# Reciprocals of attention denominators on VectorE in place of ScalarE, in a hybrid decoder layer

**Profile.** One profiled execution on the slowest core, in us unless ns is written; L12 is line 12 of the kernel. 1 busy time (PEld: TensorE's weight loads), 2 busy tenths in 40 slices (PEclk: granted clock), 3 DMA queues, 4 the chain that ended last, 5 costly groups with the idle time before them and its releaser, 6 DMA issues.

```text
span 1837.1 us, 35701 instructions; the slowest of 8 cores (1816.0 to 1837.1 us)
## 1 busy us (share of the span) xinstructions
PE 1678.8 (91%) x11208; PEld 790.5 (43%) x11208; DVE 1135.7 (62%) x1502; ACT 848.3 (46%) x1537; POOL 230.6 (13%) x477
## 2 busy tenths in 40 slices
PE   3997998878778899999999999999999999999995
PEld 1442444434545444444444444444444444444342
DVE  2873454656554556488388478558658828837746
ACT  3521234435876555255265355345435515525522
POOL 2432210000110101101001001000110100100002
PEclk9998999989897999999999999999999999999997
DMA  9696867666876454866956767676776695688501
GB/s 277 112 130 125 136 142 152 136 151 132 172 142 194 126 196 136 267 194 188 280 157 212 246 196 224 202 218 223 210 229 219 161 278 160 207 256 263 159 1 46
DMA packets 253907, 333.12 MB, mean 181 GB/s; under 512 B 111392, under 2 KB 139296, under 8 KB 252256
## 3 DMA queue, kind: packets, MB, share of 16 engines
q1 hardware_dynamic: 229632, 290.51, 52.6%
q0 software_dynamic: 11360, 33.00, 12.6%
q10 hardware_dynamic: 12736, 7.34, 1.4%
HBM read 318.03 MB, written 51.77 MB: 201 GB/s over the span
## 4 chain that ended last, share of the span: by engine, by line
PE 70%; DMA 10%; DVE 6%; issue 6%; ACT 5%; SPq 2%; POOL 1%; DVEq 0%; ACTq 0%; POOLq 0%
PE ps L739 29%; PE ps L750 12%; PE ps L665 6%; PE ps L713 6%; DMA tape<-wch 5%; PE ps L484 3%; PE ps L568 2%; PE ps L763 2%; PE ps L480 2%; PE ps L588 2%; PE ps L629 2%; PE ps L609 1%; PE ps L723 1%; DMA ring<-tape 1%; DVE CC L1213 1%
## 5 line engine op out<-in xcount | busy, mean ns | idle before, releaser
L739 PE MATMUL ps<-CC,ring 128*128 128x512 bf16 x2816 | 631.2, 382 | 19.5 <-DVE gT L1346 9.2
L739 PEld LDWEIGHTS ps<-CC,ring 128*128 128x128 bf16 x2816 | 275.4, 98 | 361.4 <-issue 38.9
L750 PE MATMUL ps<-ring,gT 128*128 128x512 bf16 x1232 | 267.5, 379 | 1.7 <-DMA ring<-tape 1.7
L1017 ACT ACTIVATE cacc<-cacc 128x512 f32<-128x512 f32 x176 | 110.9, 630 | 313.5 <-DVE cacc L1329 313.5
L1326 DVE SCALAR_TENSOR_TENSOR cacc<-abuf,cwb,cacc 128x512 f32<-128x512 f32 x176 | 131.8, 749 | 111.5 <-ACT cacc L1010 111.3
L923 ACT ACTIVATE junk<-x,mvr 128x1024 bf16<-128x1024 f32 x96 | 109.5, 1141 | 173.5 <-POOL mvr L1464 173.5
L750 PEld LDWEIGHTS ps<-ring,gT 128*128 128x128 bf16 x1232 | 120.3, 98 | 147.9 <-issue 4.0
L1346 DVE TENSOR_TENSOR gT<-cacc,ps 128x512 bf16<-128x512 f32 x176 | 120.5, 684 | 72.4 <-ACT cacc L1017 64.7
L948 ACT ACTIVATE PT<-ps 128x1024 bf16<-128x1024 f32 (+1 forms) x124 | 122.4, 1012 | 72.2 <-PE ps L568 71.8
L1007 ACT COPY abuf<-ps 128x512 f32<-128x512 f32 x176 | 101.9, 579 | 101.6 <-PE ps L739 101.6
L1272 DVE SCALAR_TENSOR_TENSOR x<-x,ps 128x1024 f32<-128x1024 f32 x32 | 38.0, 1219 | 173.5 <-PE ps L750 154.2
(11 more groups left out here) (142 smaller groups left out, 1931.8 us busy)
## 6 DMA issues: line engine op xcount, KB each, us to landing
ring<-tape SPq DMA_DIRECT2D x597, 256.0 KB, 4.2
wog<-tape SPq DMA_DIRECT2D x112, 256.0 KB, 6.0
tape<-wch POOLq DMA_DIRECT2D x84, 256.0 KB, 5.8
x<-x SPq DMA_DIRECT2D x32, 512.0 KB, 4.5
out<-x SPq DMA_DIRECT2D x32, 512.0 KB, 3.6
stage<-xT SPq DMA_DIRECT2D x14, 512.0 KB, 14.8
CC<-tape SPq DMA_DIRECT2D x22, 256.0 KB, 4.1
qkscr<-qst SPq DMA_DIRECT2D x40, 128.0 KB, 4.1
```

Of the source, the lines that this page charges most:

```text
L739: ins = pe.matmul(ps[:, 2 * half + f % 2, :], lhsT=ring[m % NR][:, 128 * kc:128 * (kc + 1)], rhs=CC[:, kc, 512 * w:512 * (w + 1)], start=( ...
L750: ins = pe.matmul(ps[:, down_bank(tt) + hf, :], lhsT=gT[:, f, 128 * tt:128 * (tt + 1)], rhs=ring[m % NR][:, 512 * hf:512 * (hf + 1)], star ...
```

**Starting point.**

- time, median of 3 runs: 1847.91 us (lowest 1842.6)
- profiled execution: 1839.14 us, slowest core's span 1837.1 us
- PE (TensorE) busy: 1678.8 us, 91%
- DVE (VectorE) busy: 1135.7 us, 62%
- ACT (ScalarE) busy: 848.3 us, 46%
- POOL (GpSimd) busy: 230.6 us, 13%
- chain that ended last: PE 70%, DMA 10%, DVE 6%, issue 6%, ACT 5%

**Task.**

```python
D_MODEL, BATCH, SEQ, HEAD_DIM = 1024, 8, 4096, 64       # 8 attention heads, 8 gMLP groups
DILATIONS = ((128, 1), (512, 4), (2048, 16))            # (window, dilation), causal
...
        h = x @ w_in[i]                                 # q, k, v, u, z
...
        q = _partial_rope(q, positions).astype(jnp.float32)
        k = _partial_rope(k, positions).astype(jnp.float32)
        attn = _dilated_attention(q, k, v.astype(jnp.float32)).astype(x.dtype).reshape(b, s, D_ATTN)
        gm = _chunked_gmlp(u, z, ln_z_g[i], ln_z_b[i], w_s[i], b_s[i])
        mix = jnp.concatenate([attn, gm], axis=-1) @ w_o[i]
        x = _layernorm(ALPHA * x + mix, ln1_g[i], ln1_b[i])
        a = _causal_dwconv(x @ w_ff_a[i], conv_w[i], conv_b[i])
        ff = (jax.nn.gelu(a, approximate=False) * (x @ w_ff_b[i])) @ w_ff_down[i]
        x = _layernorm(ALPHA * x + ff, ln2_g[i], ln2_b[i])
        gate = jax.nn.sigmoid(x @ w_ple_gate[i] + b_ple_gate[i])
        ple = gate * (p[i] @ w_ple_in[i])
        x = _layernorm(ALPHA * x + ple, ln3_g[i], ln3_b[i])
```

**Change tried.** ScalarE's two instructions per window, ln(d) out of PSUM and exp(-ln(d)) in SBUF, go. VectorE computes 1/d from PSUM into the same buffer, just ahead of the product that uses it. The semaphore that lets TensorE overwrite the denominators (`s_ln`) is now raised by VectorE's reciprocal.

```diff
--- before.py
+++ after.py
@@ -948,23 +948,10 @@
             act.activation(out=p_tile(q), in_=ps[:, 2 * (q % 2):2 * (q % 2) + 2, 0:128 * len(g["blk"])].rearrange(
                 "p a (b c) -> p a b c", c=128), func=AF.Exp, scale=0.125).then_inc(s_exp, 1)
 
-        def recip(q):
-            win = WIN[q]
-            r = rc[win % 2]
-            if win >= 2:
-                act.wait_ge(s_norm, win - 1)
-            act.wait_ge(s_acc, win + 1)
-            act.activation(out=r[:], in_=ps[:, DEN, :], func=AF.Ln).then_inc(s_ln, 1)
-            act.wait_ge(s_ln, win + 1)
-            act.activation(out=r[:], in_=r[:], func=AF.Exp, scale=-1.0).then_inc(s_rc, 1)
-
         for q in range(NG + 3):
             if q < NG:
                 exp(q)
 
-            for lag in (2, 3):
-                if q - lag in WIN and (lag == 2) == single(q - lag):
-                    recip(q - lag)
             if q in EARLY_SQ:
                 squares(0, 0, EARLY_SQ[q])
 
@@ -1209,7 +1196,9 @@
         def attn_out(q):
             win = WIN[q]
             hp, w = win // 4 % 4, 4 * (win // 16) + win % 4
-            dve.wait_ge(s_rc, win + 1)
+            dve.wait_ge(s_acc, win + 1)
+            dve.reciprocal(out=rc[win % 2][:], in_=ps[:, DEN, :]).then_inc(s_ln, 1)
+            dve.wait_ge(s_ln, win + 1)
             dve.tensor_tensor(out=CC[:, hp, 512 * w:512 * (w + 1)].rearrange("p (q r) -> p q r", r=16),
                               in0=ps[:, num_bank(win), :].rearrange("p (r q) -> p q r", r=16),
                               in1=rc[win % 2][:].rearrange("p (r q) -> p q r", r=16), op=ALU.mult).then_inc(s_norm, 1)
```

**Outcome.** The kernel now needs 4.2% more time.

The changed kernel takes 1921.51 us (median; lowest 1917.41) against 1845.26 us (lowest 1839.6) for the kernel before: ratio 1.042, 95% interval 1.0389 to 1.0451, or 76 us slower. The forecast was 1,919 us.

A forecast was written before the change was run, and what follows sets the result against it. It took TensorE's wait for the division to bound twenty windows and VectorE's work the other twelve: 44 + 19 us, plus 8 for held-up masks and clock, 71 on 1,848, gives 1,919 us; 8 in 10 between 1,868 and 1,965.

The forecast's parts named there:

- The price of the reciprocal: Reciprocal of 128x512 from PSUM on VectorE, per window: an iterated divide of five to eight passes, reckoned at 3.6 us.
- the strongest other side: All windows: reciprocal takes one pass, 0.7 us; some 20 us less in all, 1,828 us; no chance of its own given.
- The wait in the twenty windows with one bank for numerators: First half's sixteen windows and last four: TensorE waits for the division, 2.2 us more on the path each, 44 us.
- held-up masks and the lower clock: Attention windows: masks held up behind the reciprocal and a lower granted clock after longer waits, 8 us together.
- Work held up behind the reciprocal: Masks held up behind the reciprocal on VectorE; no size alone, within 8 us shared with the lower granted clock.
- The twelve windows with two banks: Windows alternating two banks: VectorE needs 8.8 us against a period of 7.2, 1.6 more each, 19 us.

**Why the prediction was right in its total, and where its terms were off.**

The change moved 1/denominator of each attention window (32 windows, 128x512) from two ScalarE instructions to one VectorE reciprocal ahead of the product of numerators and reciprocal. It made the kernel 76 us slower, 1845.3 to 1921.5 us. The main cause is the length of that reciprocal, 3.35 us against 1.4 us for the way through ScalarE. With a 0.68 us copy in the reciprocal's place and all else the same, the windows took 291.5 us from product to product (three stretches, mean of cores 4 to 7), where the changed kernel took 366.7 and the kernel before 294.9, so the whole loss went away.

**The price of the reciprocal: right.** No row before had one. The forecast took it that a divide occupies the pipe for five to eight passes, and reckoned 3.6 us from one-pass rows (0.53 us per pass of 512 elements, 0.2 fixed). Measured: 3,351 ns, from PSUM or SBUF alike, which is six passes by that reckoning. The Trainium skill, VectorE: DVE Perf Modes, section "Walkthrough: the 8-slice pipeline in each mode", tells of an iterative divide with a repeat count of 8. That the divide is iterated agrees with the measured length; eight full passes would by the same reckoning be an estimated 4.4 us, and the measurement decides. The number of passes was a choice within a wide range, so that 3.6 came so near is in part luck. Had the reciprocal taken one pass, the strongest other side, the kernel would have been no slower, as the copy shows, though the copy did not show the 20 us of gain that the forecast gave this case.

**The wait in the twenty windows with one bank for numerators: right, a little too large.** The forecast was 2.2 us more per window and 44 in all. In the trace TensorE's idle time before a window's numerators went from 2.45 to 4.50 us, 2.05 more. Over the two stretches of these windows its waits for the product grew by 35.8 us (mean of cores 4 to 7), 2.0 in each of 18 turns. But the stretches grew by 61 us, and by 61 again when only these twenty windows were changed.

**The term that was sized wrong is the clock's.** The forecast gave held-up masks and the lower clock 8 us together. After 4.50 us of idling the next 106 matmuls took 5.77 us at a mean granted clock of 0.70, part of them at 1.2 GHz; after 2.45 us they had taken 4.39 at 1.00. That is 1.4 us per window on the path, beside 2.05 us of longer wait, and the two make up the 3.44 us by which the window grew. Over the two stretches TensorE was busy 23.3 us longer (mean of cores 4 to 7; 28 on core 7) for nearly the same matmuls. That the clock is a cause and no mere companion is shown by a run in which TensorE repeated some of the interleaved projections in the wait: windows 0 to 15 took 8 us less with 96 matmuls more, the clock at 0.92 instead of 0.84. How much of the 23 us would come back at full clock no run shows beyond these 8.

**Work held up behind the reciprocal: real, and the smaller part.** With the old way kept and an unneeded reciprocal behind the product, the single-bank stretches took 16 us more, where the change takes 61. So a quarter to three tenths can come from VectorE's in-order queue alone; the rest needs the reciprocal between the sums and the product. The parts of queue, wait and clock overlap and are not to be added up.

**The twelve windows with two banks: VectorE's work on the path was right, the term twice too large.** The forecast had VectorE's own work (six masks, product and reciprocal) set a period of 8.8 us in place of 7.2, 19 us in all. The average period is 97.8 / 11 = 8.9 us, but that it agrees is luck: no kind of window has it. From the product of window 16 to that of window 23, with six masks each, the period is 10.0 us (8.2 before), of which VectorE works 8.1 and mostly waits for ScalarE's exponentials in the rest. In the last four turns there are four masks each, and the period is 7.0 us (7.4 before). The 7.2 us was the period of an undisturbed window with six masks; some windows waited for other things (13.9, 9.2 and 10.8 us on core 7), and the slower kernel does not show these (9.9, 7.2 and 6.8). So the first seven turns lost 12.4 us, the last four gained 1.8, and the term was 10.6 us, not 19. That VectorE's work is on the path was tested against its rival, the denominators' bank, on which TensorE is seen to wait 17.1 us: with the bank released early by a copy of 0.68 us that wait went, TensorE waited 23.1 us for masks instead, and the stretch grew by 6.7 us, nearly the length of the copies.

The total, 1,919 against 1,921.5 us, is partly luck. The clock took 23 us where it and the masks had 8 together; the wait was 8 us too large, and the twelve windows were 8 us too large. The three stretches lost 71.8 us in all, against the forecast's 71. Of the 9.7 us by which the first product came later (mean of cores 4 to 7), all but the 2 us of the longer reciprocal remain unexplained.

**What to carry to other kernels.**

Price an instruction by its own row; a reciprocal is not a one-pass VectorE operation here (3.35 us against 0.68 for a copy of 128x512), so two short ScalarE instructions, 1.2 us together, beat it on a path. When a wait of TensorE grows, add the slower matmuls behind it to the wait, from rows at either clock. Take the period of a loop from its whole stretch, not from its cleanest turn, and count the work of each kind of turn apart. Do not read the engine named in a wait as the bound before a run with that wait removed has become shorter.

**What the runs showed of the hardware beyond expectation.**

The length of the reciprocal does not depend on where it reads: 3,351 ns from PSUM and 3,353 ns from SBUF for 128x512, the one size measured (6.5 ns per element of a partition). A stretch of matmuls can become shorter by giving TensorE useless work in the wait ahead of it: 96 added matmuls, 217.3 us in place of 225.2.
